# A gated-delta scan whose two halves of the heads are set half a level apart

**Trace summary.** The page is one execution under the profiler, slowest core; times in us unless marked ns, Lnnn a source line. Parts: engine busy times, 40 slices in busy tenths (PEclk is TensorE's granted clock), DMA queues, the critical chain, the costliest instruction groups (busy, mean ns, idle before and its releaser), DMA issues. The chain is left out here.

```text
span 1755.9 us, 29917 instructions
## 1 busy us (share of the span) xinstructions
PE 1561.9 (89%) x12182; PEld 1038.7 (59%) x12182; DVE 579.8 (33%) x1400; ACT 412.5 (23%) x984; POOL 221.3 (13%) x330
## 2 busy tenths in 40 slices
PE   4899998999999449999978788876799999999998
PEld 3555667667767226666656666665466666665442
DVE  4211100377766223347404444443531001100233
ACT  2100011376665112122313333332200000000110
POOL 0000000255544210000020111112200000000000
PEclk8999999699999669999979989996699999999999
DMA  9302203213100340100310000000313001100121
GB/s 395 128 0 88 83 23 94 58 46 125 61 2 2 129 138 24 48 25 24 28 37 2 2 2 2 2 2 4 105 51 120 35 35 39 46 23 0 48 72 54
DMA packets 58266, 96.83 MB, mean 55 GB/s; under 512 B 17914, under 2 KB 46106, under 8 KB 53978
## 3 DMA queue, kind: packets, MB, share of 16 engines
q1 hardware_dynamic: 53322, 84.37, 14.5%
q10 hardware_dynamic: 3504, 6.42, 1.1%
q0 software_dynamic: 1312, 4.20, 0.7%
HBM read 86.58 MB, written 12.55 MB: 56 GB/s over the span
## 5 line engine op out<-in xcount | busy, mean ns | idle before, releaser
L180 PE MATMUL ogP<-hT,ow 128*128 128x352 f32 x768 | 232.6, 463 | 10.3 <-DMA oo<-in_w_o 10.3
L180 PE MATMUL gfP<-hT,gw 128*128 128x352 f32 x768 | 234.6, 463 | 5.7 <-DMA gw<-in_w_feat 5.7
L180 PEld LDWEIGHTS ogP<-hT,ow 128*128 128x128 f32 x768 | 147.2, 192 | 94.2 <-DMA oo<-in_w_o 11.9
L180 PEld LDWEIGHTS gfP<-hT,gw 128*128 128x128 f32 x768 | 145.1, 192 | 82.6 <-DMA gw<-in_w_feat 5.9
L902 POOL TENSOR_SCALAR ss<-ss,inv,gates 128x640 f32<-128x640 f32 (+7 forms) x128 | 99.4, 782 | 442.3 <-DVE inv L862 442.3
L180 PE MATMUL featP<-hT,w 128*128 128x352 f32 x384 | 115.5, 460 | 0.0
L242 PE MATMUL tokP<-cmp_place,hT 128*128 128x404 f32 (+1 forms) x288 | 98.0, 503 | 1.2 <-PEq L2103 1.2
L180 PEld LDWEIGHTS featP<-hT,w 128*128 128x128 f32 x384 | 72.2, 190 | 39.2 <-issue 0.7
L815 ACT ACTIVATE ss<-ss,low 128x640 f32<-128x640 f32 (+7 forms) x128 | 92.6, 725 | 7.6 <-DVE low L850 5.6
L1955 ACT ACTIVATE sg<-ogP 128x1056 f32<-128x1056 f32 x16 | 16.8, 1051 | 327.4 <-PE ogP L180 327.4
L772 PE MATMUL tP<-ident,ss 128*128 128x128 f32 (+6 forms) x592 | 84.5, 286 | 2.1 <-DVE ppT L718 2.1
(11 more groups left out here) (381 smaller groups left out, 2033.9 us busy)
## 6 DMA issues: line engine op xcount, KB each, us to landing
xc<-in_w_ada SPq DMA_DIRECT2D x4, 2048.0 KB, 21.4
gw<-in_w_feat SPq DMA_DIRECT2D x7, 1024.0 KB, 4.9
ow<-in_w_gm SPq DMA_DIRECT2D x7, 1024.0 KB, 5.0
xc<-in_cmp_pool SPq DMA_DIRECT2D x48, 128.0 KB, 2.1
hT<-in_xT SPq DMA_DIRECT2D x8, 528.0 KB, 7.3
w<-in_w_feat SPq DMA_DIRECT2D x4, 1024.0 KB, 5.0
qkv<-in_w_out SPq DMA_DIRECT2D x2, 2048.0 KB, 11.8
qkv<-in_x SPq DMA_DIRECT2D x8, 512.0 KB, 3.5
```

The source lines that it names most:

```text
L180: mm = pe.matmul(out[:, b, 0:TB], w[:, k, ft * P:(ft + 1) * P], x[:, k, b * TB:(b + 1) * TB], start=(k == 0), stop=(k == KT - 1))
```

**Starting point.**

- time, median of 3 runs: 1756.95 us (1751.79 to 1769.64)
- time of the profiled execution: 1757.56 us
- its span: 1755.9 us
- TensorE (PE) busy in the span: 1561.9 us (89%)
- VectorE (DVE) busy: 579.8 us (33%)
- ScalarE (ACT) busy: 412.5 us (23%)
- first product of a tile from the identity, first and last start: 923.8 and 1170.8 us

**Reference program.**

```python
decay = exp(where(tri, gc[..., :, None] - gc[..., None, :], -inf))
lmat = where(strict, einsum('...id,...jd->...ij', kb, kc) * decay, 0.0)
tmat = triangular_solve(eye + lmat, eye, left_side=True, lower=True)
u = tmat @ (vc * bc[..., None])
w = tmat @ (kb * exp(gc)[..., None])
a_intra = where(tri, einsum('...id,...jd->...ij', qc, kc) * decay, 0.0)

def step(s, xs):
    q_, k_, u_, w_, g_, a_ = xs
    v_new = u_ - w_ @ s
    o = (q_ * exp(g_)[..., None]) @ s + a_ @ v_new
    g_last = g_[..., -1:]
    s = s * exp(g_last)[..., None] + einsum('bhcd,bhce->bhde', k_ * exp(g_last - g_)[..., None], v_new)
    return s, o
```

**Modification.** The inverse `x` and its turned copy `xt` get two buffers each, by the parity of the tile. On TensorE the second half of the heads runs half a level behind the first: a level is now first product of half 0, second product of half 1 from the level before, turn of half 0, one piece of other work, then first product of half 1, second product of half 0, turn of half 1, another piece of other work. The last turn, the joining and the diagonal of a tile move into level 0 of the next tile. Both `kk` products use one PSUM tile (`XZ`), the second waiting for VectorE to have read the first; before, the second used `A[1]`. VectorE's and ScalarE's orders follow. Counts and shapes of the products stay as they are. The diff, cut to its core (the rest renames `x` and `xt`, gives the turns new numbers and adapts waits):

```diff
...
-        x = sb("x", [P, 2, 2, 2, HD])
-        xt = sb("xt", [P, 2, 2, 2, HD])
+        xs = [sb(f"x{n}", [P, 2, 2, 2, HD]) for n in range(2)]
+        xts = [sb(f"xt{n}", [P, 2, 2, 2, HD]) for n in range(2)]
...
                 def kk(t, a):
 
                     pe.wait_ge(t_out, turns(t, 2))
-                    if a == 0 and t:
-                        if t >= 2:
-                            pe.wait_ge(s_out, t - 1)
-                            pe.wait_ge(og_out, t - 1)
-                    elif t:
-                        pe.wait_ge(x_out, steps(t - 1, NL - 1, 1))
-                    bank = A[1] if a else XZ
+                    if a:
+                        pe.wait_ge(at_ready, halves(t, 0))
+                    elif t >= 2:
+                        pe.wait_ge(s_out, t - 1)
+                        pe.wait_ge(og_out, t - 1)
                     for q in range(2):
                         for e in range(2):
-                            mm = pe.matmul(bank[:, e, q * 256:(q + 1) * 256], kT[half[e], 2 * a + q, :], kq[half[e], 2 * a + q, :, :])
+                            mm = pe.matmul(XZ[:, e, q * 256:(q + 1) * 256], kT[half[e], 2 * a + q, :], kq[half[e], 2 * a + q, :, :])
                     mm.then_inc(kk_done, 1)
...
                 def turn_inverse(t, li, a):
 
-                    if a == 0:
-                        if li == 1 and t:
-                            pe.wait_ge(cross_out, t)
-                        if li > 1:
-                            pe.wait_ge(xt_out, steps(t, li - 2, 1))
-                    else:
+                    if a:
                         pe.wait_ge(xt_out, steps(t, li - 1, 0))
+                    elif li > 1:
+                        pe.wait_ge(xt_out, steps(t, li - 2, 1))
+                    elif t:
+                        pe.wait_ge(cross_out, t)
                     pe.wait_ge(x_out, steps(t, li - 1, a))
                     for q in range(2):
-                        mm = pe.transpose(Tb[:, 0, (2 * a + q) * P:(2 * a + q + 1) * P], x[:, a, q].rearrange("p e n -> p (e n)"), ident[:])
+                        mm = pe.transpose(Tb[:, 0, (2 * a + q) * P:(2 * a + q + 1) * P], xs[t % 2][:, a, q].rearrange("p e n -> p (e n)"), ident[:])
                     mm.then_inc(xt_done, 1)
...
                 def join1(t):
 
                     pe.wait_ge(x_out, steps(t, NL - 1, 1))
-                    if t + 1 < QT:
-                        pe.wait_ge(t_out, turns(t + 1, 2))
-                    else:
-                        pe.wait_ge(t_out, turns(t, 4))
+                    pe.wait_ge(t_out, turns(t, 4))
...
+                def finish_inverse(t):
+                    turn_inverse(t, NL, 0)
+                    join1(t)
+                    turn_inverse(t, NL, 1)
+
                 for t in range(QT):
                     more = t + 1 < QT
                     for li in range(NL):
+                        product1(t, li, 0)
                         if li:
-                            for a in range(2):
-                                turn_inverse(t, li, a)
-                        for a in range(2):
-                            product1(t, li, a)
+                            product2(t, li - 1, 1)
+                        elif t:
+                            product2(t - 1, NL - 1, 1)
+                        if li:
+                            turn_inverse(t, li, 0)
+                        if li == 0 and t:
+                            finish_inverse(t - 1)
+                        if li == 1 and more:
+                            rows(t + 1, 0)
+                        if li == 2 and more:
+                            rows(t + 1, 1)
+                        if li == 3 and more:
+                            turn(t + 1, 0)
+                        if li == 4:
+                            if t:
+                                state(t - 1)
+                            if more:
+                                turn(t + 1, 1)
+                        if li == 5:
+                            if more:
+                                kk(t + 1, 0)
+                            turn(t, 3)
+                        product1(t, li, 1)
                         product2(t, li, 0)
-                        if li == 0 and more:
-                            rows(t + 1, 0)
-                        if li == 1 and t:
-                            queries_state(t - 1)
-                        if li == 2 and t:
-                            new_values(t - 1)
-                        if li == 3:
+                        if li:
+                            turn_inverse(t, li, 1)
+                        if t:
+                            if li == 0:
+                                keys_state(t - 1)
+                                join2(t - 1)
+                            if li == 1:
+                                queries_state(t - 1)
+                            if li == 2:
+                                new_values(t - 1)
+                            if li == 3:
+                                outputs(t - 1)
+                        if li == 4 and more:
+                            turn(t + 1, 2)
+                        if li == 5:
+                            if more:
+                                kk(t + 1, 1)
                             turn(t, 4)
-                        if li == 4 and t:
-                            state(t - 1)
-                        if li == 5 and more:
-                            turn(t + 1, 1)
-                        product2(t, li, 1)
-                        if li == 0 and t:
-                            keys_state(t - 1)
-                        if li == 1 and more:
-                            rows(t + 1, 1)
-                        if li == 2:
-                            turn(t, 3)
-                        if li == 3 and t:
-                            outputs(t - 1)
-                        if li == 4 and more:
-                            turn(t + 1, 0)
-                        if li == 5 and more:
-                            turn(t + 1, 2)
-                    for a in range(2):
-                        turn_inverse(t, NL, a)
-                    if more:
-                        kk(t + 1, 0)
-                    join1(t)
-                    if more:
-                        kk(t + 1, 1)
-                    join2(t)
-
+                product2(QT - 1, NL - 1, 1)
+                finish_inverse(QT - 1)
+                join2(QT - 1)
...
                 def inverse_turned(t, li, a):
                     act.wait_ge(xt_done, steps(t, li - 1, a))
-                    if t and li == 1 and a == 0:
-                        act.wait_ge(m2_done, t)
-                    act.activation(xt[:, a].rearrange("p q b n -> p (q b n)"), Tb[:, 0, a * 256:(a + 1) * 256], ACT.Copy).then_inc(xt_out, 1)
+                    if t >= 2 and li == 1 and a == 0:
+                        act.wait_ge(m2_done, t - 1)
...
+                def finish_inverse(t):
+                    inverse_turned(t, NL, 0)
+                    joined1(t)
+                    inverse_turned(t, NL, 1)
+                    diagonal(t)
+                    joined2(t)
+
                 for t in range(QT):
                     more = t + 1 < QT
+                    if t:
+                        finish_inverse(t - 1)
                     for li in range(1, NL):
-                        if li == 3:
+                        if li == 5 and more:
+                            turned(t + 1, 2)
+                        inverse_turned(t, li, 0)
+                        if t and li == 3:
+                            values(t - 1)
+                        if t and li == 4:
+                            store_outputs(t - 1)
+                        if more and li in (3, 4):
+                            turned(t + 1, li - 3)
+                        if li == 5:
                             turned(t, 3)
-                        if li == 4:
-                            turned(t, 4)
-                            if t:
-                                store_outputs(t - 1)
-                        if li == 5 and more:
-                            turned(t + 1, 0)
-                        for a in range(2):
-                            inverse_turned(t, li, a)
-                        if li == 1 and more:
-                            decay(t + 1, 0)
-                        if li == 2:
-                            if t:
-                                values(t - 1)
-                            if more:
-                                decay(t + 1, 1)
-                        if li == 5 and more:
-                            turned(t + 1, 1)
-                    if more:
-                        turned(t + 1, 2)
-                    for a in range(2):
-                        inverse_turned(t, NL, a)
-                    diagonal(t)
-                    joined1(t)
-                    joined2(t)
+                        inverse_turned(t, li, 1)
+                        if more and li in (1, 2):
```

(124 more changed lines are left out.)

**Forecast.** TensorE was taken to set the pace in the scan's middle tiles, with its waits on the path. Removing 52.2 us of waits, less 13 us returning, saves 39 us: 1718 us predicted, between 1702 and 1740.

**Effect.** Change in run time: -4.2%.

The kernel after takes 1691.41 us (median of 4, 1688.93 to 1696.47), beside 1754.63 us for the kernel before: a ratio of 0.9584, with a 95% interval of 0.9539 to 0.9628.

A forecast was written before the change was run, and what follows sets the result against it.

The forecast's parts named there:

- ScalarE's copy of the turn: In the scan, the second half's turn waits until ScalarE has copied the first half's; all 34.3 us were to go.
- VectorE's mask: In the scan, TensorE's second product waits for the mask made by VectorE; all 12.2 us were to go.
- the scaled products of keys: A tile's first product waits for these on TensorE; all 5.7 us over the scan were to go.
- 13 us to come back: New waits in the joining inside level 0 and the last level: 1.6 us a tile, 13 us over 8 tiles.
- the wait for the scaling in the last level: VectorE scales two blocks of 0.69 us each before the second half's mask; the second product of keys waits for them.
- 1.6 us on every tile: Cost put on each of 8 tiles for new waits in the joining and the last level, 13 us together.
- 52 - 13 = 39 us: Net gain in the scan: 52.2 us of TensorE's waits vanish, 13 us of new waits come back.
- The rival on the slower side: In every level an answer queues about 1 us on ScalarE or VectorE; 6 us a tile return, plus 1.6 for joining; 1762 us.

**Why the prediction was right or wrong.**

The main cause is that TensorE no longer waits for the round trips to ScalarE and VectorE inside a level. A tile of the scan went from 35.46 to 27.03 us at the full granted clock, 8.43 us less, of which 6.07 were idle time of TensorE. Moving only the first products of both halves between the two turns of the old order, so that they run while ScalarE copies the first turn, already gave 30.60 us a tile, 58% of it. Setting the halves half a level apart, with the joining still at the end of its tile but work in its wait, gave 27.54 us; of these further 3.06 us, 1.23 were idle time and 1.83 busy time. Taking the joining across the border of the tile gave the last 0.51 us.

What was right: TensorE is the pacing engine, its waits lie on the path, and filling them makes the kernel faster. The forecast took three waits, 34.3 us for ScalarE's copy of the turn, 12.2 for VectorE's mask and 5.7 for the scaled products of keys, and expected all 52.2 to go; all but 0.2 us went. It expected 13 us to come back, mostly in the joining. In the scan after, TensorE waits 4.0 us for the diagonal, 3.7 and 3.1 for VectorE's corrections and 1.9 for the joined block, 12.7 in all. So the net idle time was forecast at 39 and came to 39.5 on the waits it counted. That the 13 came out is partly luck. The 6.8 us for the corrections were not among its reasons, and the wait for the scaling in the last level, which was, does not show. It put 1.6 us on every tile, but a steady tile has 1.07 us of idle time; the first and the last stretch of the scan, which it did not treat apart, have 6.9 us together.

What was wrong: the step "52 - 13 = 39 us" took the idle time in the profile for the whole of what could be won, and put the change in TensorE's busy time at nothing. The scan lost 43.3 us of idle time (56.6 to 13.3, some 4 of it in waits too small to have been counted) and 22.0 us of busy time (220.3 to 198.3), with the same matmuls. The busy time has two parts.

- Two tiles of the kernel before ran partly at half the granted clock (0.87 and 0.95 in the mean) and had 4.19 and 1.33 us more busy time than a tile at full clock, 5.5 together. The forecast had taken the clock of the tiles that it read, 1.00, for all. In the kernel after all steady tiles are at 1.00.
- The other 16.5 us go with the order of the groups. In a tile at full clock the busy time went from 28.32 to 25.96 us, 2.36 less; over the five such pairs in the middle of the scan (the clock's part taken out) that is 11.8 us, and the first stretch and the last two make up the rest. By the rows of a level, two things add up. A group in front of a wait is shown busy for longer than it holds TensorE when the next group follows at once: the first turn 0.39 against 0.27 to 0.28 us, the two groups of first products 0.69 against 0.56, so 0.25 us a level. And groups followed by a group of the other shape take longer to the next start: the second turn 0.37 against 0.27, the second products 0.39 against 0.34 to 0.35, the piece of 8 products 1.09 against 0.99, some 0.3 us a level. This split is read from rows; no run shows it alone. The run with only the first products moved between the turns took away 4.39 us of idle time a tile but only 0.47 of busy time, but its order changes shapes twice more in a level. With the first piece of other work taken from between the halves of the kernel after, a tile grew by 3.36 us, of which 1.29 were idle time.

The parts together, 43.3 + 5.5 + 16.5 = 65.3 us, are the 65.25 measured for the scan. The forecast gives no reason for the lower end of its range, 1702 us; it lies 55 us below the 1757 measured before, nearly all of the scan's idle time (56.6), so it left room for the waits to vanish without a return, and none for the busy time.

A page of the Trainium skill bears on this: "Trainium Kernel Development and Optimization", section Performance Expectations, calls matmul busy time a bad metric for how close a kernel is to roofline, because matmuls are pipelined, and names the busy share of the weight loads as one of two good ones. The traces agree: from before to after, TensorE's busy time in a tile changed by 2.36 us at equal work, while the weight loads changed by 0.55 us (22.63 and 22.08) and rose from 64% to 82% of the tile.

The rival on the slower side, an answer of ScalarE or VectorE queued for about 1 us in every level, did not occur: TensorE's idle time over a whole steady tile is 1.07 us. Its figure, 1762 us, does not follow from its own terms: 1757 - 52 + 8 x 7.6 gives 1766.

What stays open: why the granted clock of the kernel before falls in some tiles and not in others of the same order of work. The run without a piece between the halves changed two things, the wait and the number of changes between shapes, and its 2.07 us of busy time are split by rows alone. No run took away the second buffers of the inverse, or the one PSUM tile of the products of keys, by itself, so what each is worth is not shown.

**What to carry to other kernels.**

Where the pacing engine waits for another engine in a short loop, look first for work of the same loop that can stand in the wait: here the first products moved between two turns gave 4.86 of 8.43 us a tile, before any buffer was doubled. When such a wait is priced, take the steps from start to start, in the old order and in the new one, and not the idle time alone: here 2.36 of the 8.43 us were busy time, and it depended on the order, 0.47 us with the products between the turns and 2.36 with the halves half a level apart. Before a block is moved across a loop's border, try other work in its wait where it is; here that brought the tile to 27.54 us, from 31.23 and 30.19 with the wait bare, and crossing the border gave 0.51 us more.

**What the runs showed of the hardware that was not expected.**

In a bare wait of 2.00 us in front of the second joining product, the granted clock fell to half (from 2.4 to 1.2 GHz). In the trace with the joining put back it was 1.00 in the 5 us up to 1042.5, 0.74 in the 2.5 us with the wait, and 0.50 from 1045.0 to about 1050.5, with TensorE at work again from 1044.77. The product of keys with the state, 8 matmuls, took 2.00 us to the next start at half clock, and 1.09 us at full clock in the run with work in the wait. With work in that wait the clock stayed at 1.00, and a tile took 27.54 us in place of 31.23 and 30.19. The same wait of 2.00 us stands at the end of the last tile of the kernel after, and there too the granted clock was 0.50 behind it (1131.5 to 1133.0).

A group of 16 products of 64 x 64 takes 0.28 us up to the next start if another such group follows, 0.34 to 0.35 as the last of two groups before a turn, and 0.39 us when it stands alone between products of 128 x 128; a piece of 8 products of 128 x 128 takes 0.98 to 0.99 us between a turn and a 64 x 64 group, and 1.09 between two 64 x 64 groups. The Trainium skill, page "TensorEngine Tiling (Array Packing)", section Key Properties, states that a change of the tiling mode drains TensorE. The rows agree with it, and give some 0.1 us for a change; whether draining is the cause, they do not show.
